# The last value tokens in one plain fp32 step, and masks and gates as rows of the low query pass, in a decoder layer on 8 cores

**Profiler page.** How to read it: one execution, slowest core, us unless ns; L and a number is a source line. 1 busy time by engine, 2 the same in 40 slices (tenths; PEclk the granted TensorE clock), 3 DMA queues, 4 the chain that set the end, 5 groups by cost and what they waited for, 6 DMA issues and landing times.

```text
span 461.6 us, 8288 instructions; the slowest of 8 cores (457.4 to 461.6 us)
## 1 busy us (share of the span) xinstructions
PE 440.3 (95%) x3496; PEld 406.3 (88%) x3496; DVE 233.1 (50%) x415; ACT 169.0 (37%) x310; POOL 68.2 (15%) x78
## 2 busy tenths in 40 slices
PE   6799999989999999999999999988799999999997
PEld 6697999979888898988989988956499999999997
DVE  3795477667386486485753675738462111101101
ACT  3866352363263455466174155153152111100000
POOL 3005100000310310014954104006000000000000
PEclk9999999999999999999999999999999999999999
DMA  7965492510732582024214206499369999999700
GB/s 179 286 234 131 136 188 80 158 45 1 162 109 74 127 192 71 1 60 173 92 48 113 70 2 196 81 268 206 91 200 301 337 337 319 328 334 338 252 11 13
DMA packets 22197, 73.23 MB, mean 159 GB/s; under 512 B 3292, under 2 KB 4576, under 8 KB 22160
## 3 DMA queue, kind: packets, MB, share of 16 engines
q1 hardware_dynamic: 17152, 55.71, 39.9%
q0 software_dynamic: 4992, 16.99, 14.5%
q10 hardware_dynamic: 16, 0.00, 0.0%
HBM read 63.60 MB, written 9.09 MB: 157 GB/s over the span
## 4 chain that ended last, share of the span: by engine, by line
PE 70%; DVE 11%; ACT 6%; DMA 5%; issue 5%; POOL 1%; SPq 0%; DVEq 0%; ACTq 0%
PE ps L1755 12%; PE ps L1738 12%; PE ps L1327 10%; PE ps L1329 9%; PE ps L1328 9%; PE ps L1525 4%; PE ps L1506 3%; PE ps L1482 2%; DMA sb_raw<-x_all 2%; DMA sb_a<-cache_v,sb_rows 2%; DVE sb_norm L1069 2%; PE ps L1389 2%; PE ps L1368 2%; PE ps L1724 2%; DVE sb_w_lo L932 2%
## 5 line engine op out<-in xcount | busy, mean ns | idle before, releaser
L1327 PE MATMUL ps<-sb_w_hi,sb_h_hi 128*128 128x256 f32 (+3 forms) x240 | 68.7, 286 | 1.7 <-ACT sb_v L668 1.7
L1328 PE MATMUL ps<-sb_w_lo,sb_h_hi 128*128 128x256 f32 (+3 forms) x240 | 67.4, 281 | 0.0
L1329 PE MATMUL ps<-sb_w_hi,sb_h_lo 128*128 128x256 f32 (+3 forms) x240 | 67.3, 281 | 0.0
L1327 PE MATMUL ps<-sb_h_hi,sb_w_hi 128*128 128x348 f32 (+1 forms) x192 | 62.5, 326 | 0.0
L1328 PE MATMUL ps<-sb_h_lo,sb_w_hi 128*128 128x348 f32 (+1 forms) x192 | 61.9, 322 | 0.0
L1329 PE MATMUL ps<-sb_h_hi,sb_w_lo 128*128 128x348 f32 (+1 forms) x192 | 61.7, 321 | 0.0
L1738 PE MATMUL ps<-sb_h,sb_late 128*128 128x129 f32 x512 | 57.5, 274 | 0.0
L1755 PE MATMUL ps<-sb_u,sb_late 128*128 128x129 f32 x512 | 57.4, 274 | 0.0
L1738 PEld LDWEIGHTS ps<-sb_h,sb_late 128*128 128x128 f32 x512 | 57.3, 191 | 0.0
L1755 PEld LDWEIGHTS ps<-sb_u,sb_late 128*128 128x128 f32 x512 | 57.3, 191 | 0.0
L1327 PEld LDWEIGHTS ps<-sb_w_hi,sb_h_hi 128*128 128x128 f32 (+1 forms) x240 | 42.2, 176 | 5.0 <-ACT sb_v L668 1.9
(11 more groups left out here) (256 smaller groups left out, 726.2 us busy)
## 6 DMA issues: line engine op xcount, KB each, us to landing
sb_late<-w_late SPq DMA_DIRECT2D x64, 512.0 KB, 11.1
sb_raw<-w_first SPq DMA_DIRECT2D x22, 512.0 KB, 7.0
k_out<-sb_k POOLq DMA_DIRECT2D x8, 520.5 KB, 6.1
v_out<-sb_v POOLq DMA_DIRECT2D x4, 1024.0 KB, 6.3
sb_raw<-w_late SPq DMA_DIRECT2D x8, 512.0 KB, 4.2
sb_raw<-x_all SPq DMA_DIRECT2D x4, 521.0 KB, 9.1
sb_v<-x_all SPq DMA_DIRECT2D x4, 521.0 KB, 13.1
sb_cache<-w_v SPq DMA_DIRECT2D x1, 528.0 KB, 11.8
```

Of the source, the lines that this page charges most:

```text
L1327: pe.matmul(out, hi[0], hi[1], start=start, stop=False, skip_group_check=True)
L1328: pe.matmul(out, hi[0], lo[1], start=False, stop=False, skip_group_check=True)
L1329: return pe.matmul(out, lo[0], hi[1], start=False, stop=stop, skip_group_check=True)
```

**Old kernel.**

- time, median of 3 runs: 462.23 us (461.71 to 474.74)
- the profiled execution's own time: 463.35 us
- span of its slowest core (core 4): 461.6 us (all cores 457.4 to 461.6)
- granted TensorE clock, mean by core: 0.989 to 1.000
- TensorE matmuls busy: 440.3 us, 95%
- VectorE busy: 233.1 us, 50%
- ScalarE busy: 169.0 us, 37%
- GpSimd busy: 68.2 us, 15%
- chain of waits by engine: PE 70%, DVE 11%, ACT 6%, DMA 5%, issue 5%

**Task.**

```python
def stick_breaking(q, k, v, qpos, kpos, kvalid):
    z = jnp.einsum('bqhd,bkhd->bhqk', q, k).astype(jnp.float32) / math.sqrt(HEAD_DIM)
    mask = (kpos[None, :] < qpos[:, None]) & kvalid[None, :]
    log_keep = jnp.where(mask, jax.nn.log_sigmoid(-z), 0.0)
    after = lax.cumsum(log_keep, axis=3, reverse=True) - log_keep
    a = jnp.where(mask, jnp.exp(jax.nn.log_sigmoid(z) + after), 0.0)
    return jnp.einsum('bhqk,bkhd->bqhd', a.astype(v.dtype), v)

def forgetting_attn(q, k, v, cq, ck, qpos, kpos, kvalid):
    s = jnp.einsum('bqhd,bkhd->bhqk', q, k).astype(jnp.float32) / math.sqrt(HEAD_DIM)
    s = s + (jnp.swapaxes(cq, 1, 2)[:, :, :, None] - jnp.swapaxes(ck, 1, 2)[:, :, None, :])
    mask = (kpos[None, :] <= qpos[:, None]) & kvalid[None, :]
    p = jax.nn.softmax(jnp.where(mask, s, NEG), axis=-1)
    return jnp.einsum('bhqk,bkhd->bqhd', p.astype(v.dtype), v)
...
        hp = rms_norm(xp, norm_attn[l])
        q_sb, k_sb, v_sb, q_fx, k_fx, v_fx, lf = project(hp, w_in[l], b_forget[l], q_norm[l], k_norm[l])
        o_sb, o_fx = prompt_mixers(q_sb, k_sb, v_sb, q_fx, k_fx, v_fx, lf)
        xp = xp + merge(o_sb, o_fx, out_norm_sb[l], out_norm_fox[l], w_out[l])
        xp = xp + mlp(xp, norm_mlp[l], w_up[l], w_down[l])
```

**Change tried.** The last block of value groups 1 to 3 becomes two jobs, E and F. E multiplies the 18 tokens, in plain fp32 (high and low part added into the tail of a buffer, padded to 32 columns), by the raw weights: four column tiles of 32, each taking two of the eight slices of the contraction. ScalarE copies the bank to SBUF, and F adds the four tiles with a stacked 32-column identity. Both stand near the start of the group, with block 0 between them, and the raw weights stay in their slots until E is done.

The scores take two passes for each row of 348. The high pass is as before. The low pass has the low queries in rows 0 to 63 against a second copy of the high keys, made by ScalarE for each head, and in rows 64 to 127 the queries' share of mask and gates: rows that are 1 for the queries that a mask row hides, and, in forgetting heads, rows of the gates, switched on for one head by a clamp on VectorE. `kx` holds the mask and gate rows beside the key copy. The bf16 masks, their identity, and the gate pass go.

```diff
+def tail_jobs(g):
+    return [("E", g), ("V", g, 0), ("F", g)]
...
-    1: [("spread", 0)] + value_jobs(1, 0, 5),
+    1: [("spread", 0)] + tail_jobs(1) + value_jobs(1, 1, 5),
...
-    3: value_jobs(1, 5, NBLK) + [("q_sum", 0)],
+    3: value_jobs(1, 5, NBLK - 1) + [("q_sum", 0)],
...
-    5: value_jobs(2, 0, 5) + [("q_sum", 1)],
+    5: tail_jobs(2) + value_jobs(2, 1, 5) + [("q_sum", 1)],
...
-    9: value_jobs(3, 0, 1) + norm_jobs(5) + value_jobs(3, 1, 5) + [("dec_out", 0)],
+    9: tail_jobs(3) + norm_jobs(5) + value_jobs(3, 1, 5) + [("dec_out", 0)],
...
# heads_sync: the slot of a value weight is free
+                if before[0] == "V":
+                    sp.wait_ge(s["job"], JOB[("E", before[1])] + 1)
...
# heads_scalar
+            elif kind == "E":
...
+                act.activation(b["v"][:, g % 2, NBLK - 1, :], bank[:, 0:GW], ACT.Copy).then_inc(s["act_empty"], 1)
+            elif kind == "F":
+                act.activation(b["v"][0:T - SEQ, job[1] % 2, NBLK - 1, :], bank[0:T - SEQ, 0:GW], ACT.Copy,
+                               scale=b["rcol"][0:T - SEQ, NBLK - 1:NBLK]).then_inc(s["act_empty"], 1)
...
+        def keys_again(n):
+            h = n % 2
+            if n:
+                act.wait_ge(s["z"], n)
+            act.wait_ge(s["ks_hi"], n + 1)
+            act.activation(b["kx"][0:HD, n // H_FOX, 0:TP], f(b["ks"][h * HD:(h + 1) * HD, h, 0:TP]), ACT.Copy).then_inc(s["kx"], 1)
...
-            first = 0 if fox or not h else 5 if n == 7 else 2
+            first = 0 if fox or not h else {1: 5, 5: 4, 7: 5}.get(n, 2)
...
+                if not h:
+                    keys_again(n + 1)
...
# heads_vector
-            dve.wait_ge(s["qs_hi"], 4 * p + 2 * h + 2)
-            for out in (at, other):
-                dve.tensor_tensor(b["qs"][out, h, 1, :], b["q"][at, p, 0:OWN], f(b["qs"][at, h, 0, :]), ALU.subtract
-                                  ).then_inc(s["qs_lo"], 1)
...
+        def queries_low(n):
...
+            dve.tensor_tensor(b["ql"][0:HD, :, :], three_times(b["q"][at, p, 0:OWN]), three_times(f(b["qs"][at, h, :])),
+                              ALU.subtract).then_inc(s["q_lo"], 1)
+            if n >= H_FOX:
+                g = n - H_FOX
+                dve.wait_ge(s["masks"], N_MASKS)
+                dve.wait_ge(s["q_lo"], low_queries(n - 1))
+                dve.tensor_scalar(b["ql"][HD:, :, :], f(b["ql"][HD:, :, :]), b["sel"][HD:, 0, g:g + 1], b["sel"][HD:, 1, g:g + 1],
+                                  ALU.max, ALU.min).then_inc(s["q_lo"], 1)
...
# heads_tensor, run
+            elif kind == "E":
...
+                for k in range(KT):
+                    at, step, tile = PLACE[("V", g, k // 4)], k // 4, k % 4
...
+                    last = pe.matmul(bank[tile * TILE:(tile + 1) * TILE, 0:GW], tail_tokens(b)[:, k, :],
+                                     b["raw"][:, at % RAW, tile * GW:(tile + 1) * GW], start=(step == 0), stop=(step == 1),
+                                     skip_group_check=True)
+            elif kind == "F":
+                pe.wait_ge(s["act_empty"], emptied(("E", job[1])))
+                last = pe.matmul(bank[0:TILE, 0:GW], b["pick"][:, :], b["v"][:, job[1] % 2, NBLK - 1, :], start=True, stop=True)
...
# heads_tensor, scores
             pe.wait_ge(s["ks_lo"], n + 1)
-            pe.wait_ge(s["qs_lo"], 2 * n + 2)
+            pe.wait_ge(s["qs_hi"], 2 * n + 2)
+            for row in range(3):
+                t0, t1 = row * ROW, (row + 1) * ROW
+                pe.matmul(ps[:, row, 0:ROW], b["qs"][:, n % 2, :], b["ks"][:, n % 2, t0:t1], start=True, stop=False,
+                          skip_group_check=True)
+
+            pe.wait_ge(s["kx"], n + 1)
+            pe.wait_ge(s["q_lo"], low_queries(n))
...
             for row in range(3):
                 t0, t1 = row * ROW, (row + 1) * ROW
-                z = ps[:, row, 0:ROW]
-                for part in range(2):
-                    pe.matmul(z, b["qs"][:, n % 2, part, :], b["ks"][:, n % 2, t0:t1], start=(part == 0), stop=False)
-                last = pe.matmul(z, b["identb"][:, :], b["mask_fox" if fox else "mask_sb"][:, t0:t1], start=False,
-                                 stop=not fox)
-                if fox:
-                    g = n - NH // 2
-                    last = pe.matmul(z, b["sel"][:, g:g + 1].broadcast_to([P, P]), b["decay"][:, t0:t1],
-                                     start=False, stop=True)
+                last = pe.matmul(ps[:, row, 0:ROW], b["ql"][:, row, :], b["kx"][:, 1 if fox else 0, t0:t1], start=False, stop=True,
+                                 skip_group_check=True)
```

More of the change, by code:

```diff
@@ L54 @@
 TZ = 3 * ROW
+ROWS = range(HD, P)
+GATE_LO = HD + 32
+MASK_ROWS = [r for r in ROWS if r % 32 >= H_FOX]
+FULL_ROW = MASK_ROWS[-1]
+N_MASKS = 9
 RAW = 4
@@ L81, with masked_queries, mask_rows, low_queries @@
 VALUE_TILES = [(0, 7), (1, 6), (0, 5), (1, 4), (0, 3), (1, 2), (0, 1), (1, 0), (1, NBLK - 1)]
+def masked_queries(row):
+    t0, t1 = row * ROW, (row + 1) * ROW
+    first, last = SEQ - CORES, SEQ - 1
+    hidden = [q for q in range(OWN) if first - CORES * q >= t1]
+    edge = [q for q in range(OWN) if q not in hidden and last - CORES * q >= t0]
+    return hidden, edge
+def mask_rows(own_col):
+    table = np.zeros((P, N_MASKS), np.float32)
+    table[:, 0:3], table[:, 3:6], table[:, 6:9] = -1.0, 2.0 * T, -1.0
+    for row in range(3):
+        hidden, edge = masked_queries(row)
+        for r, q in zip(MASK_ROWS, edge):
+            table[r, [row, 3 + row, 6 + row]] = own_col[q], q, q
+        if hidden:
+            table[FULL_ROW, [row, 3 + row, 6 + row]] = 2.0 * T, hidden[0], hidden[-1]
+        else:
+            table[FULL_ROW, [3 + row, 6 + row]] = edge[-1] + 1, OWN - 1
+    return table
+def low_queries(n):
+    return n + 1 + max(0, n + 1 - H_FOX)
 def key_jobs(p):
@@ L96, in value_jobs, with last_values @@
     return [("V", g, blk) for blk in range(a, b)]
+def tail_jobs(g):
+    return [("E", g), ("V", g, 0), ("F", g)]
+def last_values(g):
+    return ("V", g, NBLK - 2 if g else NBLK - 1)
 def out_jobs(*tiles):
@@ L123 @@
 JOB = {job: i for i, (_, job) in enumerate(JOBS)}
-BY_ACT = ("own_sum", "V", "q_sum", "N", "spread", "o_sum")
+BY_ACT = ("own_sum", "V", "E", "F", "q_sum", "N", "spread", "o_sum")
 def emptied(job):
@@ L228, in split_before @@
     if item[0] == "V":
-        return JOB[("V", item[1] - 1, NBLK - 1)] + 1 if item[1] else 0
+        return JOB[last_values(item[1] - 1)] + 1 if item[1] else 0
     return JOB[("K", item[1] - 1, len(CHUNKS) - 1)] + 1 if item[1] else 0
@@ L440, in cached_gates, with tail_tokens @@
     return b["o"][0:PAGES, :, :].rearrange("p k t -> p (k t)")
+def tail_tokens(b):
+    return b["o"][:, KT - 2:KT, :].rearrange("p k t -> p (k t)")[:, 0:KT * TILE].rearrange("p (k t) -> p k t", t=TILE)
 def warm_up(pe, b, times):
@@ L488, in _ @@
             dve.memset(b["blockones"][:, :], 0.0).then_inc(s["copied"], 1)
-            dve.memset(f(b["sel"][:, :]), 0.0).then_inc(s["copied"], 1)
+            dve.memset(b["sel"][:, 0, :], 0.0)
+            dve.memset(b["sel"][:, 1, :], 1.0).then_inc(s["copied"], 1)
             dve.memset(b["norm"][:, T:], 0.0)
             dve.memset(f(b["ks"][:, :, TP:]), 0.0)
+            dve.memset(f(b["kx"][0:HD, :, TP:]), 0.0)
+            dve.memset(f(b["kx"][HD:, :, TP:]), NEG)
             dve.wait_ge(s["copied"], 2)
@@ L496, in _ @@
             dve.tensor_copy(b["part"][:, :], b["part_i"][:, 0:1]).then_inc(s["copied"], 1)
-            dve.tensor_copy(b["identb"][:, :], b["ident"][:, :])
             dve.memset(b["dec_t"][:, PAGES:, :], 0.0)
-            rows = [b["ident"][:, tile * TILE:tile * TILE + H_FOX] for tile in range(P // TILE)]
+            rows = [b["ident"][:, tile * TILE:(tile + 1) * TILE] for tile in range(P // TILE)]
             dve.tensor_copy(b["pick"][:, :], rows[0]).then_inc(s["picked"], 1)
@@ L503, in _ @@
                 dve.tensor_tensor(b["pick"][:, :], b["pick"][:, :], rows[tile], ALU.add).then_inc(s["picked"], 1)
-            dve.tensor_copy(b["sel"][0:H_FOX, :], b["ident"][0:H_FOX, 0:H_FOX])
-            dve.tensor_copy(b["sel"][32:32 + H_FOX, :], b["ident"][32:32 + H_FOX, 32:32 + H_FOX])
+            for r in (HD, GATE_LO):
+                dve.tensor_copy(b["sel"][r:r + H_FOX, :, :], b["ident"][r:r + H_FOX, r:r + H_FOX].unsqueeze(1).broadcast_to(
+                    [H_FOX, 2, H_FOX]))
 def heads_sync(block, d, b, s):
@@ L578, in values_out @@
         def values_out(g):
-            pool.wait_ge(s["act_empty"], emptied(("V", g, NBLK - 1)))
+            pool.wait_ge(s["act_empty"], emptied(last_values(g)))
             pool.dma_start(d["v_out"][g, 0:SEQ].rearrange("(j p) n -> p j n", p=P), b["v"][:, g % 2, 0:NBLK - 1, :]
@@ L804, in _ @@
                 act.activation(b["a"][:, :], b["a"][:, :], ACT.Ln, bias=one[:, :]).then_inc(s["l_done"], 1)
+                if not h:
+                    keys_again(n + 1)
+                if n == 0:
```

(57 more changed lines are left out.)

50 lines of the change are left out of this document (26 added, 24 removed).

**Forecast.** TensorE, busy 95% of the span, was taken as the limit, so removed passes come off: 462.2 - 14.5 (scores, last blocks, regained wait) - 0.3 (heads 14 and 15) + 0.5 (new waits) = 448 us, range 444 to 453.

**Outcome.** The change made the kernel slower: 481.7 us (median of 4 runs, 474.2 to 484.2) against 462.5 us (median of 4, 461.7 to 474.7), where 448 us, 444 to 453, was forecast. In a later session the two took 488.0 and 475.8 us. The profiled execution after took 484.2 us; its cores' spans are 467.5 to 482.5 us.

A forecast was written before the change was run, and what follows sets the result against it.

The forecast's parts named there:

- The prices of the passes: Scores: 0.16 us a pass; a forgetting head loses six passes (0.96 us), a stick-breaking head three (0.48 us).
- the four-tile step: Last value block: two rounds of 256 columns on four column tiles take about 1.1 us.
- The step that adds the four tiles: Last value block: the identity pass takes 0.45 us; with it each of three groups gains 1.2 us.
- The step that failed is the first: Where the change acts, TensorE is the limit, busy 95% of the span, so a removed pass comes off the time.
- its companion: ScalarE and VectorE, 37% and 50% busy, have idle time; fill between scores and turn hides added work; 0.5 us new waits.
- The 1.7 us wait that was to be given back: TensorE's longest wait before 300 us: ScalarE now empties five banks, not two, before its long wait, giving back 1.3 us.
- The forecast's strongest way to a slower kernel: Four tiles do not overlap, each copy delays its head's exponential by 1.07 us: about 472 us; slower had chance 0.02.

**Why the prediction was wrong.**

The main cause: TensorE's work was cut in stages whose other chain, on ScalarE and VectorE, was nearly as long as the work itself. (Stage n is the work from the scores of head n to those of head n + 1.) Part of the saved time came back as pauses of TensorE, and with these its granted clock fell from 2.4 to 1.2 GHz for 3 to 10 us at a time. On core 4, whose span grew by 6.2 us, some 15 us of passes went; TensorE is idle for 9.8 us more, and its mean clock went from 1.000 to 0.971, which by an estimate from the matmuls in the slow stretches is worth about 11 us. Neither alone outweighs the passes, the two together do. When matmuls that nobody reads were put into the pauses of three stages, about 9 us of work, the kernel got 6.6 us faster than the changed kernel in the same session (474.1 against 480.7 us, lower quartile of core spans); the same matmuls in three stages without these pauses made it 8.1 us slower.

- The prices of the passes were right but for one. A forgetting head's scores were to fall from 1.93 us to half and fell to about 1.0 by the distance of starts, a stick-breaking head's by 0.48 us and fell from 1.52 to 1.04; the four-tile step took 1.07 us where 1.1 was forecast. The step that adds the four tiles took 0.62 us where 0.45 was forecast, 0.5 us over three groups. That the tiles overlap is in the trace: eight fp32 matmuls of 256 columns took 1.07 us, and that last step, one such matmul alone, 0.62. The Trainium skill, TensorE: Matmul & The Clock Gate, section "Measured speedup vs the span model", has 2.38 times for three column tiles; the trace agrees that tiles overlap, but no run here has the untiled step to set a factor beside it.
- The step that failed is the first, that TensorE is the limit and so a pass taken out should come off the time, with its companion that both other engines have idle time and the fill hides the new copies, 0.5 us for new waits. On core 4 the idle time of TensorE grew by 9.8 us. A busy share of 95% and small waits show that TensorE came last, not by how much. The trace of the kernel before had the margin: head 4's low keys were ready at 136.63 us and its scores started at 136.91, and before head 8 it was 0.53 us; 2.75 us were taken out of each of these stages, and waits of 2.26 and 2.37 us arose. With the new last block alone, and nothing changed in the scores, the wait of 2.2 us before head 4 was there too.
- The 37% and 50% of busy time on ScalarE and VectorE are means. In stages 3, 7 and 11 the exponential, the split of the weights, two splits of keys and the turned copies come one after another, with a copy of 1.07 us now in front of the second split. The waits for the turned copies, 0.91 us in stage 3, 0.93 in stage 7 and none in stage 11 before, are 1.17, 2.33 and 2.71 us.
- The 1.7 us wait that was to be given back moved: the job with the four tiles is short, and the block behind it waits 1.76 us for a bank that ScalarE empties only after its logarithm. So that term was 0 instead of 1.3 us.
- The clock had no term in the sum. It was 1.00 throughout on core 4, the core that was read, and looked like a constant. The other seven cores of the same trace say otherwise: behind a wait of 2.35 or 2.41 us before head 14 their clock fell to half for 3 to 7 us. On core 3 of the kernel before:

```profile
312.88 0.92 PE L1482 MATMUL ps<-sb_ks,sb_qs 128*128 128x348 f32 x2 [2.41 <-DVE sb_ks L1036]
312.00:316.00 4.00, 3.12 (x12) 2.51 (x12) 3.21 (x8) 1.71 (x4) 3.19 (x4) 0.57 0.82 316
```

- The forecast's strongest way to a slower kernel (tiles that do not overlap, copies that delay every exponential) is not what happened: the tiles overlap, and ScalarE's work on head 4 began late because ScalarE waited 2.43 us for TensorE's values, not because of a copy.
- Each half loses alone: with the new last block alone the spans were 463.0 us, with the new scores alone 459.3, before 457.7; the second loss, of 1.6 us, is small against the spread between runs (up to 2 us). Together it is 468.8 (458.5 before in that session): 10.3 us more, where the two alone add 6.9. A likely reason, not tested apart, is that the short stage and the copy meet in stages 3, 7 and 11.
- Reordering did not bring it back: a value block moved to the short stages gave 471.4 us, and that with the second split of keys behind the turned copies 464.6; each time waits came up at another place. What stays open is whether a schedule exists in which the saved passes pay, and how the loss over all cores (10.3 us, and 14.0 in the later session) divides between waits and clock: the kernel with its pauses filled still has 9 us of added work in it and is 3.0 us above the kernel before in one session and 7.4 in the other.

**What to carry to other kernels.**

Before taking work from the engine that is busy 95% of the time, read in each stage how long before its last wait the other engines' chain was ready; that margin (0.28 us before head 4 here), not the work removed, is the most that can come off there. On TensorE count a new pause twice, once for itself and once for the matmuls that may run at half clock behind it, and read the granted clock stretch by stretch, on every core, before a time is forecast or explained by instructions. Adding idle matmuls in a suspected pause is a cheap test of it, if the same matmuls are also put where no pause is.

**What was not expected of the hardware.**

- In the changed kernel pauses of 2.3 us before the scores of heads 4 and 8 came with about 10 us at a clock of 0.5 each on core 4 (from 136.8 and from 215.2 us). At head 4 the clock fell inside that pause; at head 8 it fell inside the next one, of 0.90 us, 1.5 us after the scores had begun. Before the change a wait of 2.34 us before head 14 came with no fall on core 4, and one of 2.35 or 2.41 us at the same place with a fall on each of the seven other cores. In the kernel with the new last block alone one and the same wait of 2.2 us came with a fall on core 4 and not on core 3. What decides it these runs do not show.
- Added matmuls made a kernel faster: 42 of them, 128 columns in fp32, took 6.6 us off the core spans (and 7.1 us off the median time, 488.0 to 480.9).
